# The last expert pass's rows are added on TensorE, and the gathers of the other rows start at its first gate and up tile

### Which function is being tuned?

```python
def moe_swiglu(x, wr, br, w1, w3, w2):
    logits = (x @ wr).astype(jnp.float32) + br.astype(jnp.float32)
    top_val, top_idx = lax.top_k(logits, TOP_K)            # TOP_K = 2
    gates = jax.nn.softmax(top_val, axis=-1)
    combine = jnp.einsum('btk,btke->bte', gates, jax.nn.one_hot(top_idx, N_EXPERTS, dtype=jnp.float32))
    y = jnp.zeros_like(x)
    for e in range(N_EXPERTS):                              # N_EXPERTS = 8, D_EXPERT = D_MODEL = 1024
        h = jax.nn.silu(x @ w1[e]) * (x @ w3[e])
        y = y + (combine[..., e:e + 1].astype(x.dtype) * h) @ w2[e]
    return y
...
            xp = deepnorm(xp, moe_swiglu(xp, *mw), ln2_g[layer], ln2_b[layer])   # LN(ALPHA * x + f)
            xs = deepnorm(xs, moe_swiglu(xs, *mw), ln2_g[layer], ln2_b[layer])
```

### What was edited?

The last pass leaves the loop. Its hidden rows are transposed into `hTl`, 96 rows side by side, and its down projection is one product of 96 rows by 512 columns for each half of the output. The output is not stored to `r_rows`: it is copied to `olast`, and TensorE adds it to the rows it belongs to with the matrix `share`, which holds the gates (transposed: `shareT`). A row whose expert row lies in the last pass has a zero in `ggate`, the gates of the rows that are gathered. The gathers start when the other passes' stores have landed and the first gate and up tile of the last pass is done. VectorE forms the sum of residual and gathered rows (`own`), TensorE takes it into PSUM by a product with the identity, and the norm reads PSUM. The 8 sample rows are summed and normalized as four blocks of 256 columns on 32 partitions each, with nine small loads for their constants ahead of the first pass. The loops run over `many` = passes - 6, plus 5.

```diff
-            for t in range(3):
+            for t in range(2):
                 sp.wait_ge(final_ready, t + 1)
-                if t < 2:
-                    sp.dma_start(y_p[0, P * t:P * t + P, :], res[:, t, 0, :]).then_inc(y_stored, 16)
-                else:
-                    sp.dma_start(y_s[:, 0, :], res[0:8, t, 0, :]).then_inc(y_stored, 16)
-            for stored, n in ((even_stored, 3), (state_stored, 1), (kv_stored, 6), (y_stored, 3)):
+                sp.dma_start(y_p[0, P * t:P * t + P, :], res[:, t, 0, :]).then_inc(y_stored, 16)
+            sp.wait_ge(final_ready, 3)
+            for j in range(4):
+                sp.dma_start(y_s[:, 0, 256 * j:256 * j + 256], ys[32 * j:32 * j + 8, :]).then_inc(y_stored, 16)
+            for stored, n in ((even_stored, 3), (state_stored, 1), (kv_stored, 6), (y_stored, 6)):
...
+            pool.dma_start(fold4, c_comb[:, NE:NE + P]).then_inc(gb_in, 16)
+            for a, v in enumerate((ln2_g, ln2_b)):
+                for j in range(4):
+                    pool.dma_start(lgb[32 * j:32 * j + 32, a, :],
+                                   v[1:2, 256 * j:256 * j + 256].to_broadcast([32, 256])).then_inc(gb_in, 16)
...
-            with pool.Fori(5, n) as i:
+            many = pool.value_load(npass[0:1, 0:1], min_val=NE - 6, max_val=MAXP - 6)
+            with pool.Fori(5, many + 5) as i:
                 one_pass(i, 3)
-            pool.wait_ge(rows_stored, 96 + 64 * n)
+            pool.wait_ge(rows_stored, 96 + 64 * (many + 5))
+            pool.wait_ge(w13_done, tiles_at(many + 5) + 1)
             pool.sem_inc(passes_stored, 1)
...
+            def last_pass(i):
+                gate_up(i, 3)
+                pe.wait_ge(o_free, tiles_at(i))
+                turn_hidden(i, 3, 0)
+                turn_hidden(i, 3, 1)
+                pe.wait_ge(sel_ready, 4)
+                for t in range(3):
+                    m = P if t < 2 else 8
+                    mm = pe.transpose(ps[0][0:CAP, P * t:P * t + m], share[0:m, t, :], square[0:m, 0, 0:m])
+                mm.then_inc(sel_done, 1)
+                turn_hidden(i, 3, 2)
+                def down(m, half):
+                    return pe.matmul(ps[4 + half][0:CAP, :], hTl[:, m % 2, m // 2, :],
+                                     moe_slab(4 + m // 4)[:, m % 4, 512 * half:512 * half + 512],
+                                     start=(m == 0), stop=(m == KD - 1))
+                def bank_of(t, half):
+                    return ps[2 * t + half][:, :]
+                def own_sum(t):
+                    for half in range(2):
+                        pe.matmul(bank_of(t, half), ident, xrow[:, t, 512 * half:512 * half + 512], start=True, stop=False)
+                def last_sum(t):
+                    for half in range(2):
+                        mm = pe.matmul(bank_of(t, half), shareT[:, P * t:P * t + P], olast[:, 512 * half:512 * half + 512],
+                                       start=False, stop=True)
+                    mm.then_inc(sum_done, 1)
+                pe.wait_ge(h_copied, tiles_at(i) + 3)
+                arrived(4)
+                for m in range(4):
+                    for half in range(2):
+                        mm = down(m, half)
+                mm.then_inc(m_used, 1)
+                arrived(5)
+                for half in range(2):
+                    for m in range(4, KD):
+                        mm = down(m, half)
+                    mm.then_inc(w2_done, 1)
+                pe.wait_ge(sel_copied, 3)
+                pe.wait_ge(own_ready, 1)
+                own_sum(0)
+                pe.wait_ge(o_free, tiles_at(i) + 2)
+                last_sum(0)
+                pe.wait_ge(gb_in, 208)
+                for n, (lhs, rows) in enumerate(((square[0:8, 0, 0:32], xrow[0:8, 2, :]), (sgate[:, 0, :], res[0:8, 2, 0, :]),
+                                                 (sgate[:, 1, :], res[0:8, 2, 1, :]), (shareT[:, 2 * P:2 * P + 32], olast))):
+                    if n == 1:
+                        pe.wait_ge(res_in[2], 32)
+                    for j in range(4):
+                        mm = pe.matmul(ps[6][32 * j:32 * j + 32, 0:256], lhs, rows[:, 256 * j:256 * j + 256],
+                                       start=(n == 0), stop=(n == 3))
+                mm.then_inc(sum_done, 1)
+                pe.wait_ge(own_ready, 2)
+                own_sum(1)
+                last_sum(1)
+                pe.wait_ge(lpart, 1)
+                pe.matmul(ps[7][:, 16:18], fold4, lfin[:, 6:8], start=True, stop=True).then_inc(lfold, 1)
...
-            with pe.Fori(5, n) as i:
+            with pe.Fori(5, many + 5) as i:
                 for s in range(NSLOT):
                     loads[s].enter(i - 5, 32 if s < 4 else 16)
                 one_pass(i, 3, CAP)
                 for s in range(NSLOT):
-                    loads[s].leave(n - 5)
+                    loads[s].leave(many)
+            last_pass(many + 5)
...
-            with act.Fori(5, n) as i:
+            with act.Fori(5, many + 5) as i:
                 one_pass(i, 3)
+            silus_of(many + 5, 3)
+            act.activation(tstd, eps[:, 0:1].to_broadcast([P, 3]), ACT.Sqrt)
+            base = tiles_at(many + 5)
             for t in range(3):
-                m = P if t < 2 else 8
+                act.wait_ge(h_t, base + t + 1)
+                act.copy(hTl[:, :, :, 32 * t:32 * t + 32],
+                         ps[(3, 7, 3)[t]][:, 0:256].rearrange("p (h j s) -> p h j s", h=2, j=4)).then_inc(h_copied, 1)
+            act.wait_ge(sel_done, 3)
+            act.copy(shareT[:, 0:T], ps[0][0:CAP, 0:T]).then_inc(sel_copied, 1)
+            act.wait_ge(rows_stored, 96 + 64 * (many + 5))
+            for half in range(2):
+                act.wait_ge(w2_done, base + half + 1)
+                act.copy(olast[:, 512 * half:512 * half + 512], ps[4 + half][0:CAP, :]).then_inc(o_free, 1)
+            for t in range(2):
                 act.wait_ge(fvar, t + 1)
-                act.activation(fin[0:m, t, 14:15], fin[0:m, t, 13:14], ACT.Sqrt, bias=eps[0:m, 0:1]).then_inc(fstd, 1)
+                act.activation(fin[:, t, 14:15], fin[:, t, 13:14], ACT.Sqrt, bias=eps[:, 0:1]).then_inc(fstd, 1)
+            act.wait_ge(fvar, 3)
+            act.activation(lfin[:, 10:11], lfin[:, 9:10], ACT.Sqrt, scale=-1.0, bias=eps[:, 0:1]).then_inc(fstd, 1)
...
+            link(V.tensor_tensor(lgate, gate[:, 2:4, :], lin, ALU.mult))
...
+            for t in range(3):
+                V.tensor_scalar(share[:, t, :], iotac[:], lslot[:, t:t + 1], lsum[:, t:t + 1],
+                                ALU.is_equal, ALU.mult).then_inc(sel_ready, 1)
...
+            def own(t):
+                a, b = res[:, t, 0, :], res[:, t, 1, :]
+                dve.wait_ge(res_in[t], 32)
+                then(V.scalar_tensor_tensor(out=a, in0=a, scalar=ggate[:, 0, t:t + 1], in1=xrow[:, t, :],
+                                            op0=ALU.mult, op1=ALU.add))
+                V.scalar_tensor_tensor(out=xrow[:, t, :], in0=b, scalar=ggate[:, 1, t:t + 1], in1=a,
+                                       op0=ALU.mult, op1=ALU.add).then_inc(own_ready, 1)
             def centre(t):
-                m = P if t < 2 else 8
-                a, b = res[0:m, t, 0, :], res[0:m, t, 1, :]
-                dve.wait_ge(res_in[t], 32)
-                then(V.scalar_tensor_tensor(out=a, in0=a, scalar=gate[0:m, 2, t:t + 1], in1=xrow[0:m, t, :],
-                                            op0=ALU.mult, op1=ALU.add))
-                then(V.scalar_tensor_tensor(out=a, in0=b, scalar=gate[0:m, 3, t:t + 1], in1=a,
-                                            op0=ALU.mult, op1=ALU.add))
+                dve.wait_ge(sum_done, 1 + 2 * t)
                 for h in range(2):
-                    ins = V.bn_stats(fin[0:m, t, 6 * h:6 * h + 6], a[:, 512 * h:512 * h + 512])
+                    ins = V.bn_stats(fin[:, t, 6 * h:6 * h + 6], ps[2 * t + h][:, :])
                 then(ins)
-                V.bn_aggr(fin[0:m, t, 12:14], fin[0:m, t, 0:12]).then_inc(fvar, 1)
+                V.bn_aggr(fin[:, t, 12:14], fin[:, t, 0:12]).then_inc(fvar, 1)
                 dve.wait_ge(fvar, t + 1)
-                then(V.scalar_tensor_tensor(out=a, in0=a, scalar=fin[0:m, t, 12:13], in1=cache[0:m, 0:D],
-                                            op0=ALU.subtract, op1=ALU.mult))
+                for h in range(2):
+                    tail.inc(V.scalar_tensor_tensor(out=res[:, t, 0, 512 * h:512 * h + 512], in0=ps[2 * t + h][:, :],
+                                                    scalar=fin[:, t, 12:13], in1=cache[:, 512 * h:512 * h + 512],
+                                                    op0=ALU.subtract, op1=ALU.mult))
             def scale(t):
-                m = P if t < 2 else 8
-                a = res[0:m, t, 0, :]
+                a = res[:, t, 0, :]
                 dve.wait_ge(fstd, t + 1)
-                then(V.reciprocal(fin[0:m, t, 15:16], fin[0:m, t, 14:15]))
```

(130 more changed lines are left out.)

### Where does the old version spend its time?

One profiled execution on the slowest core, in us unless ns is written; L12 is line 12 of the kernel. 1 busy time (PEld: TensorE's weight loads), 2 busy tenths in 40 slices (PEclk: granted clock), 3 DMA queues, 4 the chain that ended last, 5 costly groups with the idle time before them and its releaser, 6 DMA issues.

```text
span 884.1 us, 13944 instructions
## 1 busy us (share of the span) xinstructions
PE 815.8 (92%) x5939; PEld 561.8 (64%) x5939; DVE 252.5 (29%) x700; ACT 138.2 (16%) x338; POOL 97.5 (11%) x142
## 2 busy tenths in 40 slices
PE   6999999999999999999988979989987999999930
PEld 5888878888888888867766666855333354334320
DVE  2173215000000000164586741275011021102118
ACT  0020113000000111131226651130000010000000
POOL 4300300000000000031312400011111011000030
PEclk9999999999999999999997979999999999999985
DMA  9799622538230148894214643948999999999931
GB/s 289 257 385 371 232 94 95 186 101 256 78 119 1 60 146 269 168 241 107 78 47 131 234 208 129 406 179 334 395 410 394 408 393 396 410 395 394 385 108 71
DMA packets 106553, 206.84 MB, mean 234 GB/s; under 512 B 23470, under 2 KB 60698, under 8 KB 105476
## 3 DMA queue, kind: packets, MB, share of 16 engines
q1 hardware_dynamic: 93492, 166.68, 53.4%
q0 software_dynamic: 9376, 32.80, 10.7%
q10 hardware_dynamic: 3632, 6.59, 2.1%
HBM read 192.97 MB, written 13.08 MB: 233 GB/s over the span
## 4 chain that ended last, share of the span: by engine, by line
PE 74%; SPq 9%; DVE 7%; DMA 6%; issue 2%; ACT 1%; POOL 0%; POOLq 0%; DVEq 0%; ACTq 0%
PE ps L652 45%; PE ps L1234 9%; SPq L341 8%; PE ps L1220 5%; DMA slot<-moe_w 5%; PE ps L703 2%; PE ps L1039 1%; PE ps L982 1%; PE ps L1055 1%; PE ps L990 1%; PE ps L1008 1%; PE ps L865 1%; PE ps L1022 1%; DMA scr<-r_rows,rowk 1%; DMA scr<-x_prompt 1%
## 5 line engine op out<-in xcount | busy, mean ns | idle before, releaser
L1234 PE MATMUL ps<-slot,hT 128*32 128x512 f32 x1408 | 155.2, 597 | 8.2 <-DMA slot<-moe_w 6.9
L652 PE MATMUL ps<-rw,slot 128*128 128x264 f32 x640 | 142.6, 385 | 0.0
L652 PEld LDWEIGHTS ps<-rw,slot 128*128 128x128 f32 x640 | 120.8, 189 | 21.7
L652 PE MATMUL ps<-xw,slot 128*128 128x264 f32 x512 | 121.0, 392 | 0.8 <-issue 0.8
L1234 PEld LDWEIGHTS ps<-slot,hT 128*32 128x32 f32 x1408 | 49.8, 111 | 108.9 <-issue 96.2
L652 PEld LDWEIGHTS ps<-xw,slot 128*128 128x128 f32 x512 | 97.3, 192 | 19.6 <-issue 2.3
L1220 PE MATMUL ps<-slot,hT 128*32 128x256 f32 x1408 | 79.1, 380 | 0.7 <-DMA slot<-moe_w 0.7
L652 PE MATMUL ps<-hT,slot 128*128 128x264 f32 x352 | 79.8, 386 | 0.0
L652 PEld LDWEIGHTS ps<-hT,slot 128*128 128x128 f32 x352 | 66.3, 190 | 10.9
L1220 PEld LDWEIGHTS ps<-slot,hT 128*32 128x32 f32 x1408 | 44.2, 110 | 30.8 <-DMA slot<-moe_w 1.2
L652 PE MATMUL ps<-yT,slot 128*128 128x264 f32 x256 | 59.4, 388 | 0.5 <-DVE yT L1955 0.5
(11 more groups left out here) (420 smaller groups left out, 795.4 us busy)
## 6 DMA issues: line engine op xcount, KB each, us to landing
slot<-moe_w SPq DMA_DIRECT2D x64, 1024.0 KB, 19.4
slot<-moe_w SPq DMA_DIRECT2D x16, 2048.0 KB, 23.4
slot<-ffn_w SPq DMA_DIRECT2D x22, 1024.0 KB, 8.3
slot<-ffn_w SPq DMA_DIRECT2D x8, 1408.0 KB, 6.8
slot<-w_in_even SPq DMA_DIRECT2D x4, 2048.0 KB, 14.6
r_rows<-silu ACTq DMA_DIRECT2D x1, 6144.0 KB, 31.0
slot<-w_out_even SPq DMA_DIRECT2D x2, 2048.0 KB, 24.0
slot<-w_in_odd SPq DMA_DIRECT2D x2, 2048.0 KB, 12.1
```

The source lines that it names most:

```text
L652: mm = pe.matmul(out, lhs(k), rhs(k), start=(k == 0), stop=(k == n - 1))
L1234: mm = pe.matmul(ps[t][32 * j:32 * j + 32, :].rearrange("p (w n) -> p w n", w=2), xgT[:, cap * k + 32 * t:cap * k + 32 * t + 32], moe_slab ...
```

### What were the times without the change?

| what | us |
|---|---|
| median of three runs | 886.46 (884.26 to 886.60) |
| the profiled execution, its own time | 885.64 |
| the profiled execution, its span | 884.1 |
| PE (TensorE matmul) busy | 815.8 |
| DVE (VectorE) busy | 252.5 |
| ACT (ScalarE) busy | 138.2 |
| POOL (GpSimd) busy | 97.5 |

### What was expected?

The chain at the program's end was taken to set the time: projection from 839.5 to 853.3 us, copy and sums to 856.8, VectorE to 868.1, stores to 871.1, 13.0 below 884.1; forecast 873.5 us, range 868.5 to 879.5.

### Did it help?

The edit saved 1.3% of the run time.

| | before | after |
|---|---|---|
| median, us | 886.53 (884.26 to 886.88) | 874.16 (873.37 to 875.00) |
| profiled execution: its own time / its span, us | 885.64 / 884.1 | 873.78 / 872.1 |
| last down projection ends, us | 848.5 | 854.3 |
| VectorE begins the sums and norms that set the end | 861.0 | 857.8 |
| VectorE ends | 881.8 | 869.2 |

The ratio is 0.9872, with a 95% interval of 0.9849 to 0.9896: 1.3% faster.

A forecast was written before the change was run, and what follows sets the result against it.

The forecast's parts named there:

- 12.5 us of store and gather leave the path: End of the program, after the last down projection: storing to `r_rows` and gathering back leave the chain, 12.5 us saved.
- The gathers cost nothing: Last pass: gathers of other rows can start at about 834.6 us, weights are in by 842; counted as nothing.
- The down projection starts 2 us later: Last pass: table load (1.28 us) before the copies, all three copies needed; start at about 839.5 instead of 837.5 us.
- Projection 13.8 us, copy and sums 3.5 us, VectorE 11.3 us, stores 3.0 us: Tail: 16 products end at 853.3 us, copy and first sums at 856.8, VectorE at 868.1, five stores at 871.1.
- The clock falls in the gap before the projection: Way to a slower kernel: projection and sums double, 18 us more, 891 us; slower was given 0.04.
- The span, 871.1 us: Whole program: predicted end of the last stores, 13.0 us less than the 884.1 us before.

### Why was the prediction right?

The main cause of the 12.4 us is that the last pass's output no longer goes to DRAM and back. Before, 12.5 us lay between the end of the last down projection (848.5) and VectorE's first operation (861.0): the stores, the issue of the gathers, their landing. With that round trip alone taken away from the kernel before (last pass not stored and so missing from the result, gathers begun at its first gate and up tile, VectorE's work unchanged) the kernel took 876.18 us, 0.9878 of the time before; the whole change has 0.9872. That the two come out so close is partly luck: without the round trip alone, the down projection in its old form took 3.8 us longer, which the changed kernel does not pay. With the gathers of the changed kernel held back until three quarters of the down projection were done, it took 883.98 us, and 9.4 of the 12 us were lost again.

The forecast was 873.5 us and the measured time is 874.16. Step by step:

- **12.5 us of store and gather leave the path: right.** The gathered rows are summed at 849.3 us and TensorE takes them at 854.1.
- **The gathers cost nothing: right for the changed kernel, but closer to wrong than the step made it look.** The step counted on a start at 834.6 us and on DMA engines that were idle after 842. The gathers started at 836.2, and they fill the engines from 838 to 844 us. What keeps it free is the late start: with the wait for the first gate and up tile removed, the gathers began at 827.5, the last pass's weights came later and the kernel took 880.79 us. The new form of the down projection, 32 records, keeps it free too: it took 13.97 us under the gathers and 13.97 with the gathers held back. The old form, 192 records in 11.0 us, took 14.8 us under the same gathers and 11.2 us under half of them. The prediction did not weigh this, and why the old form suffers is open.
- **The down projection starts 2 us later, for the table load before the copies and the wait for all three copies: right.** From the first silu to the projection it took 4.97 us, against 2.83 before (834.57 to 837.40), and 3.58 with the table load behind the copies. So the load, with the small square root that calls for it, is 1.4 of the 2.1 us; the load itself is 1.28 us. The Trainium skill, page "ScalarE: Activation LUTs", section "What ACT_TABLE_LOAD costs", gives about 1283 ns for it, and the trace agrees; the drain of about 1380 ns that it adds for each switch is not seen here: the load starts 0.01 us after the last silu ends, and the next activation 0.01 us after the load. The measurement decides.
- **Projection 13.8 us, copy and sums 3.5 us, VectorE 11.3 us, stores 3.0 us: right within 0.2 us each.** Measured were 13.97, 3.47, 11.44 and 2.9. The projection's 13.8 is a rounding: 10.51 / 24 x 2 x 16, the row that it was worked out from, gives 14.0.
- **The clock falls in the gap before the projection (the way to a slower kernel): it did not here, but a longer gap makes it fall.** TensorE stands still for 1.4 us before the last transposes and for 0.5 us before the projection, and the windows show 1.00 until TensorE is done. With the gathers begun earlier, the second gap grew to 1.5 us, the clock fell in just this place (0.60 and 0.55 from 844 to 848 us), and the projection took 15.44 us instead of 13.97. With the gathers held back, TensorE was 6.9 us without work, the clock fell to 0.50, and the sums took 6.3 us instead of 3.45. So the danger is real, but its price of 18 us, for a clock that stays low to the end, was too high: in these two runs the windows show 1.00 again from 848 and from 866 us on, and the fall cost 1.5 and 2.8 us. The Trainium skill, page "TensorE: Matmul & The Clock Gate", section "What's actually happening", says that the gate follows how busy TensorE has been of late; these runs agree with it.
- **The span, 871.1 us: measured 872.1.** The missing 1.0 us is mostly the start of the last pass. Its first silu comes 0.8 us later (835.34 against 834.57), which the sum had not allowed for. In the four runs that left the last pass's weights alone it came between 833.2 and 834.5, in two of them with the nine added loads and in two without; so I take it for variation and not for a price of the change. The other terms miss by 0.2 us or less, and not all to one side.

The parts beside the round trip cancel. The down projection ends 5.8 us later than before (848.5 to 854.3), and copy and sums take 3.5 us: 9.3 us added. VectorE's last stretch shrinks from 20.8 to 11.4 us: 9.4 us saved, because two sums per tile are made ahead and the 8 sample rows are handled as 256 columns and not as 1024. By this balance the rest brings nothing of its own. But the kernel that only lost the round trip left the last output out; adding it on chip is what the 9.3 us pay for, and VectorE's 9.4 us make up for them. No run shortened VectorE's work alone, so this part is read from the profiles and not tested by itself. The balance, -12.5 + 9.3 - 9.4 + 0.6 for the stores, is -12.0 us, as in the spans.

### What carries over to other kernels?

Follow the chain from the last compute of the loop to the first operation of the tail; if a result goes to DRAM and is gathered back there, add the last piece on chip and gather the rest under the last piece's compute. Place such gathers between two limits: behind the weight loads that compute is waiting for, and early enough that the sum is ready when TensorE wants it (here 14.7 us later cost 9.4 us, and 8.7 us earlier about 6). A product that is longer by itself (14.0 against 11.0 us) can be the better one under such gathers: with them the old form took 14.8 us, and the new one, with a sixth of the records, still 14.0.

### What did the runs show of the hardware?

- In the kernel before without its round trip, with the 16 DMA engines 0.97 to 0.99 busy and the six gathers in flight, TensorE worked off 16 matmul records in 4.4 us without a named wait, and ScalarE's copy came 4.5 us late. With half of the gathers left out this did not occur, though the engines were 1.00 busy from 838 to 840 us. Why is open; no packet of an instruction queue is recorded in that time.
- The half clock also came in the routing stage, long before the change acts. In the changed kernel's profile the windows (us, then busy time of PE, PEld, DVE, ACT and POOL, PEclk, DMA share, GB/s) show it from about 582 us to 600, where the kernel before had 1.00:

```profile
580.00:584.00 4.00, 4.00 (x34) 2.37 (x33) 2.30 (x16) 0.68 (x1) 0.00 (x0) 0.79 0.02 4
584.00:588.00 4.00, 4.00 (x36) 0.99 (x32) 3.38 (x23) 0.00 (x0) 0.00 (x0) 0.50 0.00 0
```

  Its first expert pass reached silu at 615.70 us, 3.3 us later than before (612.38), but the last pass only 0.8 us later. The changed kernel with its table load moved behind the copies had the same fall of the clock (first silu of these passes at 615.23), and its last pass came 0.35 us earlier than in the kernel before (834.22 against 834.57). So the delay is taken up on the way; that the weights set the pace there is likely, but was not tested. The other four kernels that were run did not have this fall.
- In the kernel before, the last of GpSimd's four 96 KB stores of the last pass took 2.18 us in the chain of waits from its issue to its landing (851.53 to 853.71). The Trainium skill, page "DMA: Bandwidth & Descriptors", section "Anatomy of one DMA — SWDGE (gpsimd) path", puts the fixed part of such a transfer at about 2.0 us, and the trace agrees: 2.18 us in all.
